# Two small sums of the sample rows: quarters of the array for the output projection, VectorE for the down projection's four sums

**Trace summary.** One profiled execution on the slowest core, in us unless ns is written; L12 is line 12 of the kernel. 1 busy time (PEld: TensorE's weight loads), 2 busy tenths in 40 slices (PEclk: granted clock), 3 DMA queues, 4 the chain that ended last, 5 costly groups with the idle time before them and its releaser, 6 DMA issues.

```text
span 898.4 us, 14902 instructions; the slowest of 8 cores (894.7 to 898.4 us)
## 1 busy us (share of the span) xinstructions
PE 866.9 (96%) x4864; PEld 449.6 (50%) x4945; DVE 418.2 (47%) x695; ACT 354.4 (39%) x625; POOL 122.1 (14%) x190
## 2 busy tenths in 40 slices
PE   4999999999999999999999999999999999999996
PEld 2667654444444444465444444444444444688443
DVE  4574565777487676754544114441144412234122
ACT  3654536564465627541333313332233312233222
POOL 4113320244004511243000000000000000000000
PEclk9999999999999999999999999999999999999999
DMA  9999952448414768978999042200420011200121
GB/s 173 163 169 197 185 144 102 124 120 192 165 47 136 177 192 177 171 106 121 217 204 181 7 137 80 63 1 24 117 94 0 1 47 48 74 1 1 34 67 67
DMA packets 91463, 97.24 MB, mean 108 GB/s; under 512 B 37725, under 2 KB 72157, under 8 KB 91372
## 3 DMA queue, kind: packets, MB, share of 16 engines
q1 hardware_dynamic: 67404, 65.88, 25.7%
q0 software_dynamic: 23984, 30.41, 23.9%
HBM read 92.35 MB, written 26.11 MB: 132 GB/s over the span
## 4 chain that ended last, share of the span: by engine, by line
PE 86%; DVE 4%; issue 4%; ACT 4%; DMA 1%; POOL 0%; DVEq 0%; ACTq 0%; SPq 0%; POOLq 0%
PE ps L595 48%; PE ps L1357 24%; PE ps L607 8%; ACT arena L573 3%; PE ps L1054 2%; DVE arena L576 1%; DVE arena L676 1%; DVE arena L696 1%; DMA arena<-xp 1%; PE ps L621 1%; PE ps L1246 1%; PE ps L906 0%; PE ps L762 0%; PE ps L779 0%; PE ps L1355 0%
## 5 line engine op out<-in xcount | busy, mean ns | idle before, releaser
L595 PE MATMUL ps<-arena 128*128 128x512 bf16 (+2 forms) x2675 | 489.8, 338 | 7.0 <-ACT arena L573 2.4
L595 PEld LDWEIGHTS ps<-arena 128*128 128x128 bf16 x2720 | 261.0, 98 | 211.9 <-issue 16.0
L573 ACT ACTIVATE arena<-ps 128x512 f32<-128x512 f32 (+7 forms) x318 | 185.8, 597 | 293.7 <-PE ps L595 205.9
L573 ACT ACTIVATE arena<-arena 128x1024 bf16<-128x1024 f32 (+6 forms) x234 | 152.2, 666 | 243.4 <-DVE arena L1371 167.6
L1357 PE MATMUL ps<-arena 128*128 128x512 bf16 x1003 | 220.6, 379 | 1.2 <-issue 0.2
L576 DVE TENSOR_TENSOR arena<-arena 128x512 bf16<-128x512 f32 (+6 forms) x214 | 146.4, 691 | 134.7 <-ACT arena L573 125.6
L1357 PEld LDWEIGHTS ps<-arena 128*128 128x128 bf16 x1024 | 100.0, 98 | 121.4 <-issue 1.3
L576 DVE TENSOR_TENSOR arena<-ps,arena 128x512 f32<-128x512 f32 (+4 forms) x153 | 105.9, 708 | 74.2 <-PE ps L595 17.4
L607 PE MATMUL ps<-arena 128*128 128x512 bf16 (+2 forms) x469 | 106.6, 379 | 0.9 <-issue 0.3
L1371 DVE SCALAR_TENSOR_TENSOR arena<-ps,arena 128x1024 f32<-128x1024 f32 (+2 forms) x18 | 22.0, 1222 | 152.5 <-PE ps L1357 138.2
L576 POOL TENSOR_TENSOR arena<-arena 128x512 f32<-128x512 bf16 (+7 forms) x78 | 77.8, 1004 | 74.7 <-DMA arena<-sth 23.6
(11 more groups left out here) (97 smaller groups left out, 237.1 us busy)
## 6 DMA issues: line engine op xcount, KB each, us to landing
arena<-xp SPq DMA_DIRECT2D x32, 512.0 KB, 6.7
arena<-w_in POOLq DMA_DIRECT2D x9, 1024.0 KB, 20.5
x1d<-arena SPq DMA_DIRECT2D x16, 512.0 KB, 5.2
arena<-w_up POOLq DMA_DIRECT2D x8, 1024.0 KB, 12.7
arena<-x1d SPq DMA_DIRECT2D x16, 512.0 KB, 4.6
y_p<-arena SPq DMA_DIRECT2D x15, 512.0 KB, 2.9
arena<-w_down POOLq DMA_DIRECT2D x5, 1024.0 KB, 25.5
h2d<-arena SPq DMA_DIRECT2D x16, 256.0 KB, 4.6
```

The costliest lines, as they stand in the source:

```text
L573: P.add("act", lambda h: h.activation(out=out, in_=in_, func=func, **kw), reads=reads, writes=writes)
L595: i = h.matmul(ps[:, bb, 0:m], lhsT=wfn(k), rhs=rfn(k, c, m), start=(k == 0), stop=(k == K - 1))
```

**Timings so far.**

| | before |
|---|---|
| time, median of 3 runs | 899.73 us (899.59 to 899.88) |
| the profiled execution | 899.98 us, span of its slowest core 898.4 us |
| spans of the eight cores | 894.7 to 898.4 us |
| granted TensorE clock | 0.996 to 0.999 of full speed on the eight cores |
| TensorE matmul busy | 866.9 us, 96% of the span |
| VectorE, ScalarE, GpSimd busy | 418.2, 354.4, 122.1 us |
| chain that ended last | TensorE 86%, VectorE 4%, ScalarE 4%, issue 4%, DMA 1% |

**Task.**

```python
def _layer(x, ...):                       # D_MODEL 1024, D_FF 4096
    ...                                   # two gated branches give ya, yb
    m = jax.nn.sigmoid(ga) * ya + jax.nn.sigmoid(gb) * yb
    x = x + m @ w_out                     # output projection
    h2 = _rmsnorm(x, g_mlp)
    x = x + jnp.square(jax.nn.relu(h2 @ w_up)) @ w_down
    return x, new_pool, S

# called once for the prompt (BATCH 8, SEQ 2048, with 16 meta tokens ahead of it)
# and once for the samples (DEC_BATCH 128, DEC_SEQ 1); then a final RMSNorm of both
```

**Patch.** The samples' output projection before was two units of eight matmuls with an eviction each; it is now one unit of 16 matmuls into the four quarters of the array, in PSUM banks 4 and 5. Its four partial sums are added to the residual by VectorE one at a time, 2, 4, 6 and 8 units later, which lies among the units of `up(0)`, and the store of the samples' rows moves from 1 to 10 units later. In `down` the copy to SBUF by ScalarE and the matmul with `sel` go; VectorE copies the first partial sum and adds the other three, at the place of the tile itself and not behind the next tile's matmuls.

```diff
@@ -331,7 +331,6 @@
         l0 = pk[:, 308:312]
         l1 = pk[:, 312:316]
         gon = pk[:, 316:317]
-        sel = pk[:, 320:336]
         ident_b, (b_idb,) = keep(128, BF16)
         smask, (b_smask,) = keep(528, BF16)
         st, b_st = keep(64, F32, 8)
@@ -1038,6 +1037,19 @@
                 rows = 128 if t < 4 else 16
                 c = 128 * t
                 X, bX = xi[t]
+                if t == 4:
+
+                    def mm(h):
+                        for k in range(8):
+                            for hf in range(2):
+                                j = 32 * (k % 4)
+                                i = h.matmul(ps[j:j + 16, 4 + hf, :], lhsT=mT[:, k, 512:528], rhs=wo[:, k, hf * 512:(hf + 1) * 512], start=(k < 4), stop=(k >= 4))
+                        return i
+                    P.add("pe", mm, reads=r_wo.bufs + r_mT.bufs, writes=b_ps[4:6])
+                    Xv = X[0:16, :].rearrange("p (a n) -> p a n", a=2)
+                    for j in range(4):
+                        tl.later(2 + 2 * j, lambda j=j: tt(Xv, ps[32 * j:32 * j + 16, 4:6, :], Xv, ALU.add, b_ps[4:6] + bX, bX))
+                    return
 
                 def ev(o, b):
                     tt(X[0:rows, half * 512:(half + 1) * 512], o, X[0:rows, half * 512:(half + 1) * 512], ALU.add, b + bX, bX)
@@ -1207,8 +1219,9 @@
                     U(u_o0, 2.0)
                 else:
                     U(lambda: u_o(t, 0))
-                    U(lambda: u_o(t, 1))
-                tl.later(1, lambda t=t: h2_a(t))
+                    if t < 4:
+                        U(lambda: u_o(t, 1))
+                tl.later(10 if t == 4 else 1, lambda t=t: h2_a(t))
 
         def load_wup(j):
             activate(r_wup[j])
@@ -1326,7 +1339,6 @@
         def down(g):
 
             seq = [0, 4, 1, 2, 3] if g == 3 else [0, 1, 2, 3]
-            pend = []
             for n, t in enumerate(seq):
                 rows = 128 if t < 4 else 16
                 c = 128 * t
@@ -1358,8 +1370,6 @@
                             return x
                         P.add("pe", mm, reads=r_aT.bufs[f0:f1] + [r.bufs[0] for r in r_wdn[f0:f1]], writes=[b_ps[b + half] for half in hs])
                 x1load(rows_of.index((g, t)) + 1)
-                while pend:
-                    pend.pop(0)()
                 halves = [[Buf("half")], [Buf("half")]]
 
                 def out(hs, rows=rows, xi=xi, bx=bx, bst=bst, s_=s_, t=t, r0=r0, src=None, bsrc=None, k=3):
@@ -1382,19 +1392,14 @@
                         P.add("sp", lambda h, c0=c0, c1=c1: h.dma_start(out=dst[:, c0:c1], in_=xi[0:rows, c0:c1]), reads=bw, dma=True, is_output=True)
                 if t == 4:
                     activate(r_cp)
-                    P.add("act", lambda h, b=b: h.activation(out=cp.rearrange("p (a n) -> p a n", a=2), in_=ps[:, b:b + 2, :], func=AF.Copy), reads=[b_ps[b], b_ps[b + 1]], writes=r_cp.bufs)
-
-                    def fin16(out=out, fin=fin):
-                        pb = banks(2)
-
-                        def mm(h):
-                            for half in range(2):
-                                x = h.matmul(ps[0:16, pb + half, :], lhsT=sel, rhs=cp[:, half * 512:(half + 1) * 512], start=True, stop=True)
-                            return x
-                        P.add("pe", mm, reads=r_cp.bufs + [b_pk], writes=[b_ps[pb], b_ps[pb + 1]])
-                        out((0, 1), src=ps[0:16, pb:pb + 2, :], bsrc=[b_ps[pb], b_ps[pb + 1]])
-                        fin(((0, 1024),))
-                    pend.append(fin16)
+                    cv = cp[0:16, :].rearrange("p (a n) -> p a n", a=2)
+                    for j in range(4):
+                        if j == 0:
+                            P.add("dve", lambda h, b=b: h.tensor_copy(out=cv, in_=ps[0:16, b:b + 2, :]), reads=[b_ps[b], b_ps[b + 1]], writes=r_cp.bufs)
+                        else:
+                            tt(cv, ps[32 * j:32 * j + 16, b:b + 2, :], cv, ALU.add, [b_ps[b], b_ps[b + 1]] + r_cp.bufs, r_cp.bufs)
+                    out((0, 1), src=cv, bsrc=r_cp.bufs)
+                    fin(((0, 1024),))
                 elif split:
                     for half in range(2):
                         out((half,), src=ps[0:rows, b + half:b + half + 1, :], bsrc=[b_ps[b + half]], k=3 + 3 * half)
```

**Outcome.** Faster: a run takes 0.5% less time than it did.

The changed kernel takes 895.87 us (median) beside 899.99 us for the kernel before in the same runs: ratio 0.995, 95% interval 0.9937 to 0.9964, so faster by 0.5%. The prediction was 895.2 us with a range of 894.3 to 896.8. The profiled execution took 894.82 us, its slowest core's span is 892.9 us, and the granted clock is 0.996 to 0.998 of full speed on all cores, as before.

A forecast was written before the change was run, and what follows sets the result against it. The prediction took TensorE, busy for 96% of the span, to bound the kernel before and after. Removing 2.7 us at the output projection and 1.8 us at the down projection, 4.5 us together, gave 895.2 us, range 894.3 to 896.8.

The forecast's parts named there:

- Output projection, forecast 2.7 us: Samples' output projection: 16 matmuls spread over four array quarters take about 0.9 us instead of 3.6 us, removing 2.7 us.
- Down projection, forecast 1.8 us: Last group's down projection: the fp32 selection adding four sums, holding TensorE from 862.08 to 863.90, is removed outright, 1.8 us.
- VectorE's additions, forecast free: Among MLP units and in the down projection: eight VectorE operations, 1.27 us each, fit in idle time or under TensorE's matmuls.
- up to a microsecond was forecast: Among the MLP units: additions make VectorE's squares up to about a microsecond late, which four PSUM banks should absorb.
- The way to a slower kernel that was named: Late squares hold ScalarE, then PSUM; all 10.2 us of VectorE work delays TensorE, 5.7 us net, 905.4 us; slower given 0.03.

**Why the prediction was right.**

The main cause: TensorE has 4.49 us less to do at two places where it was the limit, and nothing that replaces it stands in TensorE's way. The change measured 0.5% (899.99 to 895.87 us, interval of the ratio 0.9937 to 0.9964, that is 3.2 to 5.7 us less). Point by point:

- **Output projection, forecast 2.7 us.** The step was that 16 matmuls with 16 weight columns, spread over the four quarters of the array, take a quarter of the time, by the 64 of the down projection that already did so. The start of the MLP came 0.98 us after the start of the projection and no longer 3.55 us: 2.57 us. With this part alone the kernel took 897.54 us beside 900.19 (ratio 0.9971). With the same unit but all matmuls in one quarter the stretch was 3.55 us again, so it is the quarters, and not the merging of two units into one. The term was 0.13 us too large because a quarter of the time is only what the columns take: 3.55 us is 16 times 0.216 us, the pace of the MLP's matmuls (256 in 55.25 us), and 0.1 more, and 0.98 us is 4 times 0.216 us and 0.1 more. The 0.1 is there either way.
- **Down projection, forecast 1.8 us.** The step was that removing the fp32 matmuls gives back the time for which they held TensorE. They held it 1.82 us, and that came off in full, with another 0.1 us from the start of the next tile's weight loads to the fp32 ones (13.92 us before, where the same 64 matmuls at 0.216 us each need 13.81): 1.92 us counted to the end. The term was 0.12 us too small, so the forecast sum of 4.5 us met the measured 4.49 more closely than its terms because their two errors cancelled, which is luck. With this part alone the kernel took 898.08 us beside 900.19 (ratio 0.9977).
- **VectorE's additions, forecast free.** The eight operations took 1.2 to 1.3 us each, as estimated, about 10 us in all, and none reached TensorE: the 404.19 us from the MLP's start to the samples' down projection were the same with and without the four additions in them. The squares of the MLP's activations came 0.2 us late, where up to a microsecond was forecast: an addition of 1.20 us is little longer than the 1.14 us for which VectorE idled between two squares.
- **The way to a slower kernel that was named** (late squares hold ScalarE, then PSUM, then TensorE) did not come about. With all four additions in one piece of 5.17 us the squares did come 4.2 us late and ScalarE did wait 3.22 us, but the kernel took 895.84 us, as with the additions spread. ScalarE's relu that waited for VectorE set its PSUM bank free about 0.7 us before TensorE began the unit that takes this bank next (447.68 and 448.40 us; which unit that is follows from the order in the kernel's code). So the buffers held the delay; by these two times, one longer by more than 0.7 us should have reached TensorE, which no run tried.
- **The median's 4.1 us against the traces' 4.5 us.** The stretches that the change touches or could delay, from the samples' output projection to the last scaling of the output, repeat to 0.02 us from core to core, and from kernel to kernel where the code at the place is the same, but for 0.35 us more in the kernel with a single quarter, whose cause is open. What lies ahead of them does not repeat: cores of one execution are up to 3.8 us apart when they reach the samples' down projection. The difference of 0.4 us lies inside the interval and was not traced further.

The Trainium skill's page "TensorE: Matmul & The Clock Gate" (Part 3, on packing small matmuls) says that matmuls with few weight columns run at the same time when their outputs lie in different 32-partition groups, and gives 2.38 times for three tiles of 32 columns. This case's traces agree in kind: four quarters gave 3.55/0.98 = 3.6 times, and one quarter none. The Trainium skill's page "FP8 and Floating Point Precision" (TensorE Precision Notes) says that a true fp32 matmul makes four passes. The trace agrees: the two fp32 matmuls of 512 columns, four records, held TensorE 1.82 us, eight times 0.216 us and 0.1 more.

**What to carry to other kernels.**

Where TensorE is the limit, as here, a matmul with few weight columns cost as much as a full one (0.216 us for 512 streamed columns), and an fp32 one that only adds partial sums four times that. Putting four of the first side by side, and giving the second to a VectorE with time to spare, came off the end in full. Read the gain from where the next work on the engine starts, not from busy totals. Before spreading work thinly over another engine, see how far that engine may fall behind: here two buffers and four PSUM banks held a delay of 4 us, with about 0.7 us left, and it did not matter whether the additions were spread.

**What the runs showed of the hardware.**

- VectorE's operation on 16 partitions by 1024 elements took 1.20 to 1.29 us, the one on 128 partitions by 1024 elements 1.28 us, and the one on 16 by 512 elements 0.68 us: the time went with the elements per partition and not with the number of partitions, so four partial sums on 16 partitions cost four full operations.
- Each change between bf16 matmuls of 128 and of 16 weight columns shows 0.42 or 0.43 us in which no weights are loaded, whether the 16 columns use one quarter or four; start to start, a block of narrow matmuls between wide ones cost about 0.1 us more than its matmuls (3.55 us for 16 at 0.216 us, 0.98 us for a quarter of that).
